# Expert weights of a routed MoE layer loaded as pairs of adjacent rows

**Profiler page.** How to read it: one execution, slowest core, us unless ns; L and a number is a source line. 1 busy time by engine, 2 the same in 40 slices (tenths; PEclk the granted TensorE clock), 3 DMA queues, 4 the chain that set the end, 5 groups by cost and what they waited for, 6 DMA issues and landing times.

```text
span 1259.0 us, 31631 instructions
## 1 busy us (share of the span) xinstructions
PE 986.8 (78%) x13385; PEld 605.3 (48%) x13386; DVE 157.1 (12%) x356; ACT 166.8 (13%) x433; POOL 97.6 (8%) x311
## 2 busy tenths in 40 slices
PE   3249999987979686855777789997779968689964
PEld 1147787744645353433444445554445544345532
DVE  0001401244101010100000001110101100011102
ACT  2011512031101010100010101110101110101101
POOL 0000000001111010100010101110101110101100
PEclk9569999985989898988898989998989998999988
DMA  8933558578999999999999997999999999999997
GB/s 317 364 144 134 218 224 351 208 289 350 407 408 409 410 409 410 410 409 409 410 410 409 410 410 306 411 409 410 410 409 410 410 410 409 410 410 410 409 410 290
DMA packets 120334, 461.46 MB, mean 367 GB/s; under 512 B 4141, under 2 KB 6998, under 8 KB 120054
## 3 DMA queue, kind: packets, MB, share of 16 engines
q1 hardware_dynamic: 114784, 456.14, 91.4%
q10 hardware_dynamic: 5526, 4.97, 1.3%
HBM read 458.48 MB, written 2.62 MB: 366 GB/s over the span
## 4 chain that ended last, share of the span: by engine, by line
SPq 52%; PE 27%; DMA 11%; ACTq 4%; issue 3%; DVE 1%; ACT 1%; POOL 0%; POOLq 0%; DVEq 0%
SPq L332 26%; SPq L340 16%; DMA weight_slots<-w_mlp 10%; PE banks L1297 9%; PE banks L1078 7%; SPq L338 6%; PE banks L1197 2%; PE banks L1209 2%; ACTq L484 2%; DMA weight_slots<-parked 2%; SPq L311 1%; PE banks L1041 1%; PE banks L1117 1%; SPq L370 1%; PE banks L1290 1%
## 5 line engine op out<-in xcount | busy, mean ns | idle before, releaser
L1297 PE MATMUL banks<-weight_slots,work_sb 128*32 128x256 f32 x9408 | 580.4, 399 | 33.7 <-ACT work_sb L697 27.4
L1297 PEld LDWEIGHTS banks<-weight_slots,work_sb 128*32 128x32 f32 x9408 | 323.2, 116 | 267.1 <-issue 43.6
L1290 PE MATMUL banks<-b1q,bsel 128*32 128x256 f32 x784 | 70.4, 433 | 152.5 <-DMA weight_slots<-w_mlp 145.4
L1078 PE MATMUL banks<-weight_slots 128*128 128x256 f32 x400 | 90.0, 387 | 38.0 <-DVE weight_slots L760 38.0
L1290 PEld LDWEIGHTS banks<-b1q,bsel 128*32 128x32 f32 x784 | 22.4, 115 | 182.7 <-DMA weight_slots<-w_mlp 105.0
L1078 PEld LDWEIGHTS banks<-weight_slots 128*128 128x128 f32 x400 | 77.2, 194 | 50.6 <-issue 40.0
L451 POOL TENSOR_TENSOR gsel<-sel,gates 128x128 f32<-128x128 f32 x98 | 37.0, 399 | 769.5 <-PE banks L1324 769.2
L985 DVE TENSOR_SCALAR work_sb<-banks 128x256 f32<-128x256 f32 x49 | 20.8, 424 | 570.6 <-PE banks L1297 570.6
L689 ACT ACTIVATE work_sb<-work_sb 128x256 f32<-128x256 f32 x49 | 20.4, 416 | 329.9 <-DVE work_sb L985 329.9
L678 ACT COPY work_sb<-banks 128x256 f32<-128x256 f32 x50 | 18.6, 372 | 314.5 <-PE banks L1283 314.5
L1276 PE MATMUL banks<-work_sb,gm 32*128 32x256 f32 x800 | 57.3, 400 | 0.6 <-ACT work_sb L700 0.6
(11 more groups left out here) (189 smaller groups left out, 467.5 us busy)
## 6 DMA issues: line engine op xcount, KB each, us to landing
weight_slots<-w_mlp SPq DMA_DIRECT2D x64, 4096.0 KB, 27.9
weight_slots<-w_mlp SPq DMA_DIRECT2D x64, 2048.0 KB, 29.0
weight_slots<-w_mod SPq DMA_DIRECT2D x4, 4096.0 KB, 17.3
weight_slots<-w_mod SPq DMA_DIRECT2D x4, 2048.0 KB, 18.9
weight_slots<-w_in SPq DMA_DIRECT2D x2, 4096.0 KB, 23.8
weight_slots<-w_in SPq DMA_DIRECT2D x2, 2048.0 KB, 32.5
weight_slots<-w_out SPq DMA_DIRECT2D x1, 4096.0 KB, 20.9
weight_slots<-w_in SPq DMA_DIRECT2D x1, 3072.0 KB, 16.9
```

Source lines behind the costliest of these rows:

```text
L1078: last = mm(b[:, 0:SEQ], w[:, k, cols], hT[:, k, :], start=(k == 0), stop=(k == KT - 1))
L1290: mm(bank[part[q], :], bsel[:, bias_row + q // 2, :], b1q[:, (q % 2) * QW:(q % 2 + 1) * QW], start=True, stop=False)
L1297: last = mm(bank[part[q], :], turned[:, at:at + BLK], w[:, k, cols[q]], start=(bias_row is None and k == 0), stop=(k == KT - 1))
```

**Starting point.**

- time, median of 3 runs: 1262.68 us (1261.89 to 1262.98)
- span of the profiled execution: 1259.0 us
- PE busy: 986.8 us (78%)
- DMA queue q1, share of 16 engines: 91.4%
- bytes moved, mean rate: 461.46 MB, 367 GB/s
- w_mlp1 loads: 64 of 4096 KB, 27.9 us from issue to landing
- w_mlp2 loads: 64 of 2048 KB, 29.0 us from issue to landing
- POOL, DVE, ACT busy: 97.6, 157.1, 166.8 us

**Task.**

```python
top_vals, top_idx = lax.top_k(logits, TOP_K)          # 4 of 32 experts per token
...
def expert_block(args):                                # rows of one expert
    xb, e = args
    hb = xb @ w1[e] + b1[e]                            # w1[e]: 1024 x 2048
    g, lin = hb[:, :D_EXPERT], hb[:, D_EXPERT:]
    g = jnp.minimum(g, SWIGLU_LIMIT)
    lin = jnp.clip(lin, -SWIGLU_LIMIT, SWIGLU_LIMIT)
    act = g * jax.nn.sigmoid(SWIGLU_ALPHA * g) * (lin + 1.0)
    return act @ w2[e] + b2[e]                         # w2[e]: 1024 x 1024
```

**Change tried.** The views of both weights put two adjacent rows of an expert's matrix on one partition. A run of one partition is then 2 x 8 KB = 16 KB of `w_mlp1` (all 2048 columns of two rows) and 2 x 4 KB = 8 KB of `w_mlp2`; before, each was 4 KB. The row order within the contraction changes, so the transposes of the activations take even columns, then odd columns. Slot 0 now holds rows 0 to 511 of `w_mlp1` with gate and linear columns, slot 1 rows 512 to 1023. TensorE computes gate and linear for the lower half, then gate, the next block's gather and linear for the upper half; a new semaphore `lower_read` frees slot 0.

```diff
--- before.py
+++ after.py
@@ -38,6 +38,7 @@
 MAX_BLOCKS = SEQ // BLK
 HALF = 512
 NQ, QW = 4, D // 4
+PAIR = 2
 QUARTER = 32
 ALPHA, LIMIT, EPS = 1.702, 7.0, 1e-6
 SLOTS, PIECE = 6, KT * D
@@ -261,6 +262,7 @@
         gather_full, xturn_full, gm_full, g_full, l_full, aturn_full, res_full, combined = map(
             sem, ("gather_full", "xturn_full", "gm_full", "g_full", "l_full", "aturn_full",
                   "res_full", "combined"))
+        lower_read = sem("lower_read")
         reloaded, fsq_ready, normed, first_out_ready, out_ready, out_done = map(sem, (
             "reloaded", "fsq_ready", "normed", "first_out_ready", "out_ready", "out_done"))
 
@@ -271,8 +273,18 @@
         w_mod, w_in = piece(t["w_mod"][0]), piece(t["w_in"][0])
         w_br_attn, w_br_sg = piece(t["w_br_attn"][0]), piece(t["w_br_sg"][0])
         w_out = piece(t["w_out"][0])
-        w1 = t["w_mlp1"].rearrange("l e (k p) n -> (l e) p k n", p=P)
-        w2 = t["w_mlp2"].rearrange("l e (k p) n -> (l e) p k n", p=P)
+        w1 = t["w_mlp1"].rearrange("l e (q p j) n -> (l e) p q (j n)", p=P, j=PAIR)
+        w2 = t["w_mlp2"].rearrange("l e (q p j) n -> (l e) p q (j n)", p=P, j=PAIR)
+
+        def w1_half(s):
+            return W[:, s].rearrange("p k n -> p (k n)").rearrange("p (k n) -> p k n", n=2 * D)
+
+        def w1_dest(s):
+            return W[:, s].rearrange("p k n -> p (k n)").rearrange("p (q n) -> p q n", q=2)
+
+        def w2_dest(s, rows_half):
+            return W[:, s, rows_half].rearrange("p k n -> p (k n)").rearrange("p (q n) -> p q n", q=2)
+
         x_dram = t["x"].rearrange("b (t p) n -> p (b t) n", p=P)
         out_dram = out.rearrange("b (t p) n -> p (b t) n", p=P)
         IN_W = t["w_in"].shape[2]
@@ -325,30 +337,35 @@
                 else:
                     sp.dma_start(W[:, s], w_out).then_inc(slot_full[s], 16)
 
+            def load_w1(e, s, upper):
+
+                sp.dma_start(w1_dest(s), w1[e, :, 2 * upper:2 * upper + 2]).then_inc(slot_full[s], 16)
+
             def load_w2(e, half):
 
-                for rows_half, done in ((slice(0, 4), slot_full[3 * half + 2]),
-                                        (slice(4, 8), w2_rest_full[half])):
-                    sp.dma_start(W[:, 3 * half + 2, rows_half], w2[e, :, rows_half]).then_inc(done, 16)
+                for rows_half, pairs, done in (
+                        (slice(0, 4), slice(0, 2), slot_full[3 * half + 2]),
+                        (slice(4, 8), slice(2, 4), w2_rest_full[half])):
+                    sp.dma_start(w2_dest(3 * half + 2, rows_half), w2[e, :, pairs]).then_inc(done, 16)
 
             def load(e, half, value):
 
                 s = 3 * half
-                sp.wait_ge(g_full, value)
-                sp.dma_start(W[:, s], w1[e, :, :, 0:D]).then_inc(slot_full[s], 16)
+                sp.wait_ge(lower_read, value)
+                load_w1(e, s, 0)
                 sp.wait_ge(l_full, value)
-                sp.dma_start(W[:, s + 1], w1[e, :, :, D:2 * D]).then_inc(slot_full[s + 1], 16)
+                load_w1(e, s + 1, 1)
                 sp.wait_ge(res_full, value)
                 load_w2(e, half)
 
 
             sp.wait_ge(*piece_done[FRONT_PIECES - 3])
-            sp.dma_start(W[:, 0], w1[0, :, :, 0:D]).then_inc(slot_full[0], 16)
+            load_w1(0, 0, 0)
             sp.wait_ge(*piece_done[FRONT_PIECES - 2])
-            sp.dma_start(W[:, 1], w1[0, :, :, D:2 * D]).then_inc(slot_full[1], 16)
+            load_w1(0, 1, 1)
 
             sp.wait_ge(merged_ready, KT)
-            sp.dma_start(W[:, 3], w1[1, :, :, 0:D]).then_inc(slot_full[3], 16)
+            load_w1(1, 3, 0)
             sp.wait_ge(*piece_done[FRONT_PIECES - 1])
             load_w2(0, 0)
 
@@ -358,7 +375,7 @@
             sp.dma_start(park[:, TT * D:(TT + 1) * D], rows[:, 3, :]).then_inc(parked, 16)
             sp.wait_ge(parked, 32)
             sp.wait_ge(front_done, 1)
-            sp.dma_start(W[:, 4], w1[1, :, :, D:2 * D]).then_inc(slot_full[4], 16)
+            load_w1(1, 4, 1)
             load_w2(1, 1)
             sp.wait_ge(order_ready, 1)
             used = sp.alloc_register("blocks_used")
@@ -374,7 +391,7 @@
 
             n = sp.value_load(nblk[0:1, EXPERTS - 2:EXPERTS - 1], min_val=1, max_val=MAX_BLOCKS)
             sp.reg_add(used, used, n)
-            sp.wait_ge(g_full, sp.snap(used))
+            sp.wait_ge(lower_read, sp.snap(used))
             sp.dma_start(W[:, 0, 0:TT + 1, :].rearrange("p k n -> p (k n)"),
                          park).then_inc(reloaded, 16)
             sp.wait_ge(first_out_ready, 1)
@@ -1253,8 +1270,8 @@
             open_sums((0, 1))
 
 
-            for done in (xturn_full, gm_full, g_full, l_full, aturn_full, res_full, combined,
-                         gather_full):
+            for done in (xturn_full, gm_full, g_full, lower_read, l_full, aturn_full, res_full,
+                         combined, gather_full):
                 pe.sem_inc(done, 1)
             pe.wait_ge(table_ready, 1)
             blk = pe.alloc_register("pe_block")
@@ -1280,23 +1297,26 @@
             def turn(bank, rows_sb, full):
 
                 for j in range(2):
-                    last = tr(bank[:, j * P:(j + 1) * P], rows_sb[:, j * P:(j + 1) * P], ident[:])
+                    last = tr(bank[:, j * P:(j + 1) * P],
+                              rows_sb.rearrange("p (n j) -> p j n", j=PAIR)[:, j, :], ident[:])
                 last.then_inc(full, 1)
 
-            def layer(bank, w, turned, bias_row, full, rest=None):
-
-                if bias_row is not None:
-                    for q in range(NQ):
-                        mm(bank[part[q], :], bsel[:, bias_row + q // 2, :],
-                           b1q[:, (q % 2) * QW:(q % 2 + 1) * QW], start=True, stop=False)
-                for k in range(KT):
-                    if k == 4 and rest is not None:
-                        pe.wait_ge(*rest)
+            def add_bias(bank, bias_row):
+
+                for q in range(NQ):
+                    mm(bank[part[q], :], bsel[:, bias_row + q // 2, :],
+                       b1q[:, (q % 2) * QW:(q % 2 + 1) * QW], start=True, stop=False)
+
+            def half_layer(bank, w, first_col, turned, upper, begins, done):
+
+                for k in range(4 * upper, 4 * upper + 4):
                     at = (k % 2) * P + (k // 2) * BLK
                     for q in range(NQ):
-                        last = mm(bank[part[q], :], turned[:, at:at + BLK], w[:, k, cols[q]],
-                                  start=(bias_row is None and k == 0), stop=(k == KT - 1))
-                last.then_inc(full, 1)
+                        c = first_col + q * QW
+                        last = mm(bank[part[q], :], turned[:, at:at + BLK], w[:, k % 4, c:c + QW],
+                                  start=(begins and k == 0), stop=(k == KT - 1))
+                if done is not None:
+                    last.then_inc(done, 1)
 
             def expert_block(base, full, full_rest):
 
@@ -1307,13 +1327,18 @@
                 pe.wait_ge(bsel_ready, this)
                 pe.wait_ge(xgT_ready, this)
                 pe.wait_ge(slot_full[base], full)
-                layer(bank_g, W[:, base], xgT, 0, g_full)
+                lower, upper = w1_half(base), w1_half(base + 1)
+                add_bias(bank_g, 0)
+                half_layer(bank_g, lower, 0, xgT, 0, False, None)
+                pe.wait_ge(actT_ready, prev)
+                add_bias(bank_l, 2)
+                half_layer(bank_l, lower, D, xgT, 0, False, lower_read)
+                pe.wait_ge(slot_full[base + 1], full)
+                half_layer(bank_g, upper, 0, xgT, 1, False, g_full)
 
                 pe.wait_ge(sel_ready, following)
                 gather()
-                pe.wait_ge(actT_ready, prev)
-                pe.wait_ge(slot_full[base + 1], full)
-                layer(bank_l, W[:, base + 1], xgT, 2, l_full)
+                half_layer(bank_l, upper, D, xgT, 1, False, l_full)
                 pe.wait_ge(res_ready, prev)
                 combine(False)
                 pe.wait_ge(xg_evac, following)
@@ -1329,8 +1354,9 @@
                 pe.wait_ge(actT_ready, this)
                 pe.wait_ge(xgT_ready, following)
                 pe.wait_ge(slot_full[base + 2], full)
-                layer(bank_y, W[:, base + 2], actT, None, res_full,
-                      (w2_rest_full[base // 3], full_rest))
+                half_layer(bank_y, W[:, base + 2, 0:4], 0, actT, 0, True, None)
+                pe.wait_ge(w2_rest_full[base // 3], full_rest)
+                half_layer(bank_y, W[:, base + 2, 4:8], 0, actT, 1, True, res_full)
                 pe.reg_add(blk, blk, 1)
 
 
```

**Outcome.** The edit saved 2.7% of the run time.

The changed kernel takes 1227.15 us (median of 4 runs, 1226.0 to 1229.07) against 1262.29 us for the kernel before (4 runs, 1261.1 to 1262.98). The ratio is 0.9725, 95% interval 0.9711 to 0.9738: 35.1 us less. The span of the profiled executions fell from 1259.0 to 1225.3 us.

The account below looks back on a forecast made before the run. The prediction took the kernel from 300 us on to be bound by the queue transferring expert weights. From 1262.7 us it took 19 for longer packets and added 2.5 given back: 1246 us, range 1235 to 1259.

Parts of the forecast that it names:

- The bound: From 300 us on, transfer of the expert weights sets the time, not arithmetic; TensorE waits 141.6 us for w_mlp.
- The step that failed: Expert-weight queue: 418 GB/s for 12 KB reload runs gives about 5 ns fixed per packet; longer packets save 19 us.
- the same sum: Whole kernel: 1262.7 us, less 19 for longer packets, plus 2.5 given back, makes 1246 us.
- The strongest rival: Expert weights: long runs no faster than 4 KB ones, later slot release costs about 1 us in eight experts: 1270 us; slower 0.10.
- What is given back: Expert part: longer stops where compute holds transfers, and later release of the second slot, charged 2 to 3 us together.
- a stop of the queue near 770 us: Slice at 306 GB/s: compute held transfers about 8 us; a faster queue lengthens it, within the 2 to 3 us charge.
- the later release of the second slot: Gather and half of each product now stand between the second slot's arrival and release; within the 2 to 3 us charge.

Follow-up runs that it names:

- its control with whole packets: The changed kernel with each 4 MB load of w_mlp1 issued as two loads of 2 MB, still in 16 KB runs: 1229.35 us.

**Why the prediction was wrong: the gain of a long packet was sized at half.**

It forecast 1246 us (1235 to 1259), and 1227.15 was measured. The gain came from longer packets, as forecast; the fixed cost that each packet saves was put at about half of what it is.

**The main cause.** The kernel is bound by the queue that loads the expert weights, and each packet costs about 9.4 ns beside its bytes: from 320 to 740 us a packet of 4096 B took 160.2 ns of an engine before, and one of 12.3 KB on average 463.6 ns after. The change cuts the packets of the expert weights from 98304 to 32768, 4096 fewer for each of the 16 DMA engines, and 4096 x 9.4 ns = 38.5 us. In the trace the steady rate rises from 410 to 427 GB/s, and 402.7 MB then take 943.0 us in place of 982.1, which is 39.1 us. A kernel with everything of the change, but with each 16 KB stretch of `w_mlp1` read from HBM in the same order but cut into four packets of 4 KB, took 1255.4 us where its control with whole packets took 1229.4: 26.0 us for 3072 packets for each engine, or 8.5 ns each by the times. Over the 370 MB between the 80th and the 450th MB of the queue, which are expert weights alone, their traces differ by 26.4 us (905.2 and 878.8) for 2835 packets on each engine: 9.3 ns each. The weights ahead of and behind that stretch brought nothing.

**The bound was right.** The forecast that the expert part is bound by transfer, and that TensorE's busy 78% doesn't matter, held: the queue is full in both traces, and TensorE still waits 127.3 us for weights.

**The step that failed: 418 GB/s for 12 KB runs, and so about 5 ns fixed for each packet and 19 us for the change.** The fixed part measured about 9.4 ns, and the packets saved were worth 38.5 us. The forecast took the rate of long packets from windows of 0.5 us in the tail, where the parked rows come back in runs of 12 KB. In such a window the 16 engines finish 17 packets: 17 x 12,288 B / 0.5 us = 418 GB/s. One packet more reads 442, one fewer 393, and the next two windows of the kernel before did (busy time by engine, then clock, DMA share, GB/s):

```profile
1245.50:1246.00 0.50, 0.50 (x12) 0.13 (x4) 0.00 (x0) 0.00 (x0) 0.00 (x0) 1.00 1.04 442
1246.00:1246.50 0.50, 0.12 (x4) 0.00 (x0) 0.00 (x0) 0.32 (x1) 0.00 (x0) 1.00 0.93 393
```

A step of 6% can't tell 418 from 426. Longer windows, over weights alone and then over the reload with the last weights ahead of it, say:

```profile
1230.00:1242.00 12.00, 7.89 (x102) 4.38 (x94) 1.27 (x3) 1.54 (x5) 0.00 (x0) 0.86 1.03 410
1242.00:1247.00 5.00, 4.17 (x69) 2.20 (x73) 0.00 (x0) 0.94 (x3) 0.00 (x0) 1.00 1.04 431
1242.00:1246.50 4.50, 3.87 (x64) 1.87 (x64) 0.00 (x0) 0.45 (x2) 0.00 (x0) 1.00 1.05 435
```

431 to 435 GB/s. The expert weights of the two traces, before and after, lie on a line of about 9.4 ns for each packet and 36.8 ns for each 1000 bytes, and that gives 426 at 12 KB, so even these are a little high (a packet counts where it ends). But they would have pointed to a rate clearly over 418, and to a gain of well over 19 us. So would the records of the packets: in the trace of the kernel before, the 128 packets of the reload took 465 ns each from start to end and those of 4 KB 164 ns, from 320 to 740 us. The difference is 36.8 ns for each 1000 bytes, where the forecast's 38.8 ns for each KB is 37.9; with 160.2 ns for a packet of 4096 B it leaves about 9.5 ns fixed. With 39 us in place of 19 the same sum ends at 1262.7 - 39 + 2.5 = 1226 us. The strongest rival, that long runs bring no rate at all, rested on the same thin reading.

**What is given back was right at the stop, and left out the start.** The forecast charged 2 to 3 us in all, above all for a stop of the queue near 770 us, where one expert has several blocks and compute holds the slots. Windows of the two kernels around it (same columns), before:

```profile
740.00:800.00 60.00, 57.34 (x996) 34.19 (x991) 6.79 (x16) 8.29 (x24) 7.22 (x24) 1.00 0.90 356
```

and after:

```profile
740.00:800.00 60.00, 57.30 (x988) 34.81 (x984) 6.66 (x16) 8.29 (x24) 7.22 (x24) 1.00 0.84 354
```

TensorE is busy 57.3 of 60 us in both, at a granted clock of 1.00: here it is the limit. Against the steady rate the queue loses (410 - 356) / 410 x 60 = 7.9 us before and (427 - 354) / 427 x 60 = 10.3 us after. That is 2.4 us given back. Over the 370 MB between the 80th and the 450th MB of the queue, in which this stop lies, each engine moved 3768 packets fewer: 3768 x 9.4 ns = 35.4 us, less 2.4 is 33.0, and the two traces took 911.7 and 878.4 us, 33.3 less. So no cost shows for the later release of the second slot, for which the forecast charged too. The other 328 of the 4096 packets would be worth 3.1 us, and the traces show 0.4 for them: the first 80 MB were moved at 323.3 us before and 323.1 after. Much of that stretch is the front, where the queue is not always full. The forecast gave all the weights the faster rate and charged nothing for this. The spans of the two profiled executions differ by 33.7 us in all, the medians of the times by 35.1.

**The new order was rightly given no gain.** With the slots divided by contraction halves but single rows (8 KB and 4 KB runs) the kernel took 1244.3 us, and with `w_mlp2` alone in pairs in the old slots 1253.2 us. Their rates, 417 and 413 GB/s, are those that 9.4 ns for each packet gives (417.2 and 413.1). What the division by halves is worth is that a slot can then hold whole rows.

The Trainium skill, DMA: Bandwidth & Descriptors, section "Where 436 GB/s comes from", puts the ceiling of a core's transfers into on-chip memory at 435.2 GB/s. The trace agrees: 426 to 427 measured, and 434 (16 x 1000 / 36.8) as the limit for endless packets by the two costs above. The section "Why small descriptors are slow (HBM only)" of the same page gives a fixed cost of about 3 cycles for each packet; at the 850 MHz of that page this is an estimate of 3.5 ns. The runs here show about 9.4 ns, and the measurement decides.

**What to carry to other kernels.**

Where one full DMA queue sets the time, count its packets: at 4 KB a packet the fixed part was 9.4 of 160 ns, so going from 4 KB to 16 KB and 8 KB was worth 4% of the rate. Look for a layout in which a partition takes adjacent rows. Here its price was another order of the contraction, and no time for that shows in these runs. Where compute holds the slots nothing of such a gain is left: there a faster queue only waits longer.

Read a rate only from a stretch that holds hundreds of packets for each value you want to tell apart; in a window of one packet for each engine the last digit is chance. The time from issue to landing is no measure of a transfer's rate when the queue is full: here it rose from 27.9 to 37.0 us while the rate rose too.

**What the runs showed of the hardware.**

- A run of 16 KB on one partition stands in the profile as one packet: packets fell by exactly 65536.
- The cost of a transfer was a straight line in packets and bytes: about 9.4 ns for each packet of an engine and 36.8 ns for each 1000 bytes, found from two kernels and met by the rates of three others within 1 GB/s (413, 417, 413).
- Reading a 16 KB stretch of HBM in order brought nothing when it was cut into 4 KB packets: 1255.4 us against 1229.4 with whole packets.
- With fewer packets SyncE was held less in issuing the same bytes: 358 us in 118 loads from 320 us on, against 768 us before. Between the two kernels with the same 176 loads it was 385 us with whole packets and 751 us with `w_mlp1` cut into 4 KB. This fits a queue whose room goes by packets rather than by bytes; that was not tested by itself.
